# SSD scan of a hybrid diffusion backbone: pairwise decay sums by a matmul with a strict triangle, no clamp

**Trace summary.** How to read it: one execution, slowest core, us unless ns; L and a number is a source line. 1 busy time by engine, 2 the same in 40 slices (tenths; PEclk the granted TensorE clock), 3 DMA queues, 4 the chain that set the end, 5 groups by cost and what they waited for, 6 DMA issues and landing times. The chain is left out here.

```text
span 5059.3 us, 44902 instructions
## 1 busy us (share of the span) xinstructions
PE 4300.3 (85%) x14062; PEld 2155.0 (43%) x14062; DVE 2939.0 (58%) x6302; ACT 1826.0 (36%) x5212; POOL 1619.2 (32%) x1414
## 2 busy tenths in 40 slices
PE   5999778797888888888888888699878888888887
PEld 3665466543333333334333332355533334333332
DVE  2330299724666666666666665214646666666665
ACT  1110123202444444444444444104424444444443
POOL 0000165302444444444434443000024444444443
PEclk8999898898999999999999999899989999999999
DMA  4542000217999999999999999210179999999998
GB/s 188 198 166 94 24 1 1 108 58 291 419 420 420 419 418 411 419 415 413 418 413 416 419 411 411 105 50 2 59 287 420 420 418 419 416 411 417 414 417 352
DMA packets 218687, 1515.04 MB, mean 299 GB/s; under 512 B 25465, under 2 KB 26425, under 8 KB 47825
## 3 DMA queue, kind: packets, MB, share of 16 engines
q0 software_dynamic: 184320, 1342.26, 64.3%
q1 hardware_dynamic: 34128, 169.91, 8.8%
HBM read 1495.20 MB, written 16.88 MB: 299 GB/s over the span
## 5 line engine op out<-in xcount | busy, mean ns | idle before, releaser
L1058 PE MATMUL ps<-pe_ring,pe_diag 128*128 128x512 f32 x5120 | 2491.2, 623 | 485.5 <-ACT pe_diag L1126 478.2
L1013 POOL DMA_INDIRECT pe_ring<-in_peer_uv,pe_ids x1280 | 1393.1, 1088 | 2670.1 <-PE ps L1058 1740.5
L1268 DVE CUSTOM_DVE_ANT_0 pe_ring<-pe_ring,pe_h 128x1024 f32<-128x1024 f32 x1280 | 1568.8, 1226 | 1075.7 <-DMA pe_ring<-in_peer_uv,pe_ids 1075.7
L1058 PEld LDWEIGHTS ps<-pe_ring,pe_diag 128*128 128x128 f32 x5120 | 927.9, 194 | 1895.2 <-ACT pe_diag L1126 1067.5
L1118 ACT ACTIVATE pe_act<-pe_dot 128x1 f32<-128x1 f32 x1280 | 259.5, 203 | 1705.3 <-DVE pe_dot L1268 1703.4
L1126 ACT ACTIVATE pe_diag<-ident,pe_weight 128x128 f32<-128x128 f32 x1280 | 514.4, 402 | 41.9
L1122 ACT ACTIVATE pe_weight<-pe_act,pe_gates 128x1 f32<-128x1 f32 x1280 | 377.4, 295 | 47.2 <-ACT pe_act L1118 1.1
L1028 PE MATMUL ps<-pe_wq,pe_hT 128*128 128x256 f32 x1280 | 294.6, 384 | 1.6 <-ACT pe_hT L1143 1.6
L1028 PEld LDWEIGHTS ps<-pe_wq,pe_hT 128*128 128x128 f32 x1280 | 246.4, 193 | 68.1 <-issue 37.7
L371 PE MATMUL ps<-y 128*128 128x512 f32 (+1 forms) x768 | 256.0, 492 | 6.8 <-DMA y<-in_w_xbc 6.8
L539 ACT ACTIVATE sc_w<-sc_seg,sc_ncs 128x128 f32<-128x128 f32 x384 | 119.3, 390 | 242.3 <-DVE sc_seg L732 242.0
(11 more groups left out here) (214 smaller groups left out, 3796.5 us busy)
## 6 DMA issues: line engine op xcount, KB each, us to landing
ip_wz<-in_ada_w SPq DMA_DIRECT2D x20, 2048.0 KB, 7.5
pe_ring<-in_peer_uv,pe_ids POOLq DMA_INDIRECT x1280, 15.4
pe_wq<-in_peer_q_w SPq DMA_DIRECT2D x16, 1024.0 KB, 19.3
y<-in_w_xbc SPq DMA_DIRECT2D x24, 512.0 KB, 4.9
ada_w<-in_ada_w SPq DMA_DIRECT2D x4, 2048.0 KB, 13.6
ip_wz<-in_w_z SPq DMA_DIRECT2D x4, 2048.0 KB, 7.7
so_w<-in_ssd_out_w SPq DMA_DIRECT2D x4, 2048.0 KB, 17.5
ap_w<-in_w_qk SPq DMA_DIRECT2D x16, 512.0 KB, 3.5
```

The source lines that it names most:

```text
L1013: pool.indirect_dma_start(out=ring[:, n % SLOTS, :], out_offset=None, in_=ins[f"peer_uv{layer}"], in_offset=bass.IndirectOffsetOnAxis(ap=i ...
L1058: mm = nc.tensor.matmul(k.ps[:, 3 + 2 * (t % 2) + b, :], diag[:, n % NDIAG, :], ring[:, n % SLOTS, D + b * BANK:D + (b + 1) * BANK], start ...
L1268: V.tensor_tensor_reduce(out=ring[:, n % SLOTS, 0:D], in0=ring[:, n % SLOTS, 0:D], in1=h[:, t % 2, :], scale=1.0, scalar=0.0, op0=ALU.mult ...
```

**Old kernel.**

| what | value |
|---|---|
| time, median of 3 runs | 5065.1 us (5060.2 to 5065.76) |
| profiled execution, its own time | 5061.11 us |
| its span | 5059.3 us |
| mean granted TensorE clock | 0.953 |
| first and last start of an instruction of the scan's loop that writes sc_w | 613.3, 971 us |
| scan, 640 to 700 us: PE, DVE, ACT, POOL busy | 47.66, 58.75, 17.32, 38.94 us |
| scan, 880 to 940 us: PE, DVE, ACT, POOL busy | 52.05, 55.16, 21.30, 32.97 us |
| granted clock in those two stretches | 0.86, 0.91 |
| POOL in the scan: sc_w 96 times, sc_xdt 12 times, start of y 6 times | 145.3, 45.2, 23.5 us |

**Task.**

```python
def step(h, inp):
    cs = jnp.cumsum(dtc * a, axis=1)
    seg = cs[:, :, None] - cs[:, None, :]
    decay = jnp.exp(jnp.where(lower, seg, -jnp.inf))
    cb = jnp.einsum('bign,bjgn->bijg', cf, bf)
    w = cb[..., None] * decay * dtc[:, None]
    y = jnp.einsum('bijgr,bjgrp->bigrp', w, xf)
    y = y + jnp.einsum('bign,bgrpn->bigrp', cf, h) * jnp.exp(cs)[..., None]
    y = y + d[..., None].astype(jnp.float32) * xf
    w_end = jnp.exp(cs[:, -1:] - cs) * dtc
    h = jnp.exp(cs[:, -1])[..., None, None] * h + jnp.einsum('bjgr,bjgn,bjgrp->bgrpn', w_end, bf, xf)
```

**Patch.** The weights of the sums' matmul become a strict triangle (1 - tri, made once by VectorE), and its moving operand becomes the triangle times dt*a, built by ScalarE as four Copy instructions with a per-partition scale for each half group (`build`, three half groups ahead, four buffers). One matmul of 128x512 for each half group then leaves the pairwise sums in PSUM, and ScalarE takes the exponential of all 512 columns straight from there. The clamp, its SBUF tile and the negated sums are gone. The first step of each direction no longer scales, decays or adds a state that is zero: its state is copied from PSUM. x is weighed a group at a time instead of a step at a time, and semaphores stand in for VectorE's drains.

```diff
...
     nc, ins = k.nc, k.ins
     AHEAD = 2
     WS = 2 * (AHEAD + 1)
+    NB = 4
     with ExitStack() as ctx:
         sb = sbuf(ctx, nc)
...
-        ncs = sb("sc_ncs", [P, NT, DH])
+        strict = sb("sc_strict", [P, 2, P])
         xdt = sb("sc_xdt", [P, 2, DI])
-        xw = sb("sc_xw", [P, DI])
+        xw = sb("sc_xw", [P, GROUPS, BANK])
         cbm = sb("sc_cbm", [P, AHEAD + 1, P])
-        seg = sb("sc_seg", [P, 4, BANK])
+        dtri = sb("sc_dtri", [P, NB, BANK])
+        off = sb("sc_off", [P, BANK])
         w = sb("sc_w", [P, WS, BANK])
-        off = sb("sc_off", [P, BANK])
-        xdt_ready, xw_ready, zero_state = k.sem("sc_xdt_ready"), k.sem("sc_xw_ready"), k.sem("sc_zero_state")
+        xdt_ready, xw_ready = k.sem("sc_xdt_ready"), k.sem("sc_xw_ready")
         cb_full, cb_masked = k.sem("sc_cb_full"), k.sem("sc_cb_masked")
-        row_full, clamped, exped, weighed = k.sem("sc_row_full"), k.sem("sc_clamped"), k.sem("sc_exped"), k.sem("sc_weighed")
+        built, seg_full, exped, weighed = k.sem("sc_built"), k.sem("sc_seg_full"), k.sem("sc_exped"), k.sem("sc_weighed")
+        decayed, off_added = k.sem("sc_decayed"), k.sem("sc_off_added")
         steps = [(0, c) for c in (4, 5, 0, 1, 2, 3)] + [(1, c) for c in (5, 4, 3, 2, 1, 0)]
...
             nc.scalar.activation(a[:], a[:], ACT.Exp).then_inc(pre["decay"], 1)
             act.wait_ge(pre["absolute"], 1)
             nc.scalar.activation(tmp[1][:], tmp[0][:], ACT.Exp, scale=-1.0).then_inc(pre["exped"], 1)
+            def build(n):
+                (d, c), g = steps[n // 2 // GROUPS], n // 2 % GROUPS
+                if n >= NB:
+                    act.wait_ge(seg_full, n - NB + 1)
+                for r in range(4):
+                    h = d * HEADS + g * HPG + (n % 2) * 4 + r
+                    last = nc.scalar.activation(dtri[:, n % NB, r * P:(r + 1) * P], k.tri[:, d, :], ACT.Copy, scale=dta[:, c, h:h + 1])
+                last.then_inc(built, 1)
+            def exp_seg(n):
+                act.wait_ge(seg_full, n + 1)
+                if n >= WS:
+                    act.wait_ge(y_full, (n - WS) // 2 + 1)
+                nc.scalar.activation(w[:, n % WS, :], k.ps[:, n % 2, :], ACT.Exp).then_inc(exped, 1)
+            act.wait_ge(pre["dta"], 1)
+            for n in range(NB - 1):
+                build(n)
             act.wait_ge(pre["cs"], 1)
             nc.scalar.activation(flat(ecs), flat(cs), ACT.Exp)
             nc.scalar.activation(flat(wend), flat(wend), ACT.Exp)
             nc.scalar.activation(flat(etot), flat(etot), ACT.Exp).then_inc(pre["ecs"], 1)
-            for i, (d, c) in enumerate(steps):
-                for q in range(2 * GROUPS):
-                    n = i * 2 * GROUPS + q
-                    act.wait_ge(clamped, n + 1)
-                    if n >= WS:
-                        act.wait_ge(y_full, (n - WS) // 2 + 1)
-                    for r in range(4):
-                        h = d * HEADS + q * 4 + r
-                        last = nc.scalar.activation(w[:, n % WS, r * P:(r + 1) * P], seg[:, n % 4, r * P:(r + 1) * P], ACT.Exp,
-                                                    bias=ncs[:, c, h:h + 1])
-                    last.then_inc(exped, 1)
+            for n in range(2 * NG):
+                if n + NB - 1 < 2 * NG:
+                    build(n + NB - 1)
+                exp_seg(n)
         @block.gpsimd
         def _(pool):
...
             for o, m in ((0, k.tri[:, 0, :]), (1, k.tri[:, 1, :]), (2, k.ones[:])):
                 mm = nc.tensor.matmul(k.ps[:, o, 0:NT * DH], m, flat(dta), start=True, stop=True)
             mm.then_inc(pre["sums"], 1)
-            pe.wait_ge(pre["ready"], 1)
+            pe.wait_ge(pre["cs"], 1)
             def c_b(G):
...
                 nc.tensor.matmul(k.ps[:, 2, 0:P], bct[:, g, c * P:(c + 1) * P], bct[:, MB + g, c * P:(c + 1) * P],
                                  start=True, stop=True).then_inc(cb_full, 1)
-            def rows(n):
-                (d, c), g = steps[n // 2 // GROUPS], n // 2 % GROUPS
+            def seg_sums(n):
+                d = steps[n // 2 // GROUPS][0]
+                pe.wait_ge(built, n + 1)
                 if n >= 2:
-                    pe.wait_ge(clamped, n - 1)
-                for r in range(4):
-                    h = d * HEADS + g * HPG + (n % 2) * 4 + r
-                    mm = nc.tensor.matmul(k.ps[:, n % 2, r * P:(r + 1) * P], bcast(dta[:, c, h:h + 1], [P, P]), k.tri[:, d, :],
-                                          start=True, stop=True)
-                mm.then_inc(row_full, 1)
+                    pe.wait_ge(exped, n - 1)
+                nc.tensor.matmul(k.ps[:, n % 2, :], strict[:, d, :], dtri[:, n % NB, :], start=True, stop=True).then_inc(seg_full, 1)
             def y_of_state(G):
                 i, g = G // GROUPS, G % GROUPS
                 c = steps[i][1]
-                if G >= 1:
-                    pe.wait_ge(off_read, G)
                 if i in (0, NT):
-                    pe.wait_ge(zero_state, 1 + i // NT)
-                else:
-                    pe.wait_ge(s_read, G - GROUPS + 1)
+                    return
+                if i != 1 or g:
+                    pe.wait_ge(off_read, G - GROUPS * (1 + i // NT))
+                pe.wait_ge(s_read, G - GROUPS + 1)
                 nc.tensor.matmul(k.ps[:, 5, :], bct[:, MB + g, c * P:(c + 1) * P], state[:, g * BANK:(g + 1) * BANK],
                                  start=True, stop=True).then_inc(off_full, 1)
             def chunk_state(G):
                 i, g = G // GROUPS, G % GROUPS
                 c = steps[i][1]
-                pe.wait_ge(xw_ready, i + 1)
+                pe.wait_ge(xw_ready, G + 1)
                 if G >= 2:
                     pe.wait_ge(s_read, G - 1)
-                nc.tensor.matmul(k.ps[:, 6 + G % 2, :], xb[:, c, DI + g * P:DI + (g + 1) * P], xw[:, g * BANK:(g + 1) * BANK],
+                nc.tensor.matmul(k.ps[:, 6 + G % 2, :], xb[:, c, DI + g * P:DI + (g + 1) * P], xw[:, g, :],
                                  start=True, stop=True).then_inc(s_full, 1)
             def y_of_chunk(G):
...
                 if G >= 0:
                     y_of_state(G)
                 if F < NG:
-                    rows(2 * F)
+                    seg_sums(2 * F)
                 if G >= 0:
                     chunk_state(G)
                 if F < NG:
-                    rows(2 * F + 1)
+                    seg_sums(2 * F + 1)
                 if G >= 0:
                     y_of_chunk(G)
...
         def _(dve):
             dve.wait_ge(small_in, 32)
             v = flat(dt)
+            nc.vector.tensor_scalar(strict[:], k.tri[:], -1.0, 1.0, ALU.mult, ALU.add)
             nc.vector.scalar_tensor_tensor(out=tmp[0][:], in0=v, scalar=-1.0, in1=v, op0=ALU.mult, op1=ALU.max).then_inc(pre["absolute"], 1)
...
             nc.vector.tensor_copy(cs[:, :, HEADS:DH], sums[1][:, :, HEADS:DH])
             nc.vector.tensor_copy(etot[:], sums[2])
             dve.drain()
-            nc.vector.tensor_tensor(wend[:], etot[:], cs[:], ALU.subtract)
-            nc.vector.tensor_scalar(ncs[:], cs[:], -1.0, None, ALU.mult).then_inc(pre["cs"], 1)
+            nc.vector.tensor_tensor(wend[:], etot[:], cs[:], ALU.subtract).then_inc(pre["cs"], 1)
             dve.wait_ge(pre["cs"], 1)
             dve.wait_ge(pre["ecs"], 1)
-            nc.vector.tensor_tensor(wend[:], wend[:], dt[:], ALU.mult)
-            nc.vector.memset(state[:], 0.0).then_inc(zero_state, 1)
-            dve.drain()
-            dve.sem_inc(pre["ready"], 1)
+            nc.vector.tensor_tensor(wend[:], wend[:], dt[:], ALU.mult).then_inc(pre["ready"], 1)
             heads = lambda t: t.rearrange("p (h e) -> p h e", h=HPG)
-            def weigh_ends(i):
+            def weigh_end(G):
+                i, g = G // GROUPS, G % GROUPS
                 d, c = steps[i]
-                if i:
-                    dve.wait_ge(s_full, i * GROUPS)
-                nc.vector.tensor_tensor(xw[:].rearrange("p (h e) -> p h e", h=HEADS), xb[:, c, 0:DI].rearrange("p (h e) -> p h e", h=HEADS),
-                                        bcast(wend[:, c, d * HEADS:(d + 1) * HEADS].unsqueeze(2), [P, HEADS, HD]), ALU.mult).then_inc(xw_ready, 1)
-                if i == NT:
-                    dve.wait_ge(s_read, i * GROUPS)
-                    nc.vector.memset(state[:], 0.0).then_inc(zero_state, 1)
-                    dve.drain()
+                if G >= GROUPS:
+                    dve.wait_ge(s_full, G - GROUPS + 1)
+                h = d * HEADS + g * HPG
+                nc.vector.tensor_tensor(heads(xw[:, g, :]), heads(xb[:, c, g * BANK:(g + 1) * BANK]),
+                                        bcast(wend[:, c, h:h + HPG].unsqueeze(2), [P, HPG, HD]), ALU.mult).then_inc(xw_ready, 1)
+            def add_off(G):
+                i, g = G // GROUPS, G % GROUPS
+                d, c = steps[i]
+                dve.wait_ge(off_full, G - GROUPS * (1 + i // NT) + 1)
+                if i < NT:
```

(67 more changed lines are left out.)

**Effect.** Run time went down by 1.8%.

The changed kernel took 4972.04 us (median of 4 runs, 4970.69 to 4975.04) against 5063.87 us before on the same chip: a ratio of 0.982, 95% interval 0.9803 to 0.9837, so 91.8 us less. The range of the prediction ended at 4984.

A forecast was written before the change was run, and what follows sets the result against it. VectorE was taken to bound the scan, with GpSimd and TensorE limits close by: a loop of about 362 us falls to about 302, 60 saved, giving 5005 us, range 4984 to 5028.

The forecast's parts named there:

- VectorE bounds the scan: Scan loop: VectorE busy 58.75 of 60 us from 640 to 700 and 55.16 from 880 to 940, while TensorE has idle time.
- What goes from VectorE: Scan loop: clamps 65.5 us, first steps 25 to 30, memsets 3; some 90 us less if nothing else bound, leaving 272.
- GpSimd and VectorE hold each other up: Scan loop, both working from SBUF: a pair of GpSimd products took 4.54 us over a VectorE weighing, against 1.53 for one.
- floor near 280: Scan loop: GpSimd's 214 us stay and VectorE's SBUF-only work, about 75 us, must fit between: about 280 us.
- TensorE 5.6 to 6.4 us a group: Scan loop: TensorE keeps its columns, six matmul groups a turn; 265 to 305 us in all, clock 0.86 to 0.91 before.
- ScalarE near 4 us a group: Scan loop: ScalarE gains eight copies a group, about 2.47 us, and ends near 4 us: no limit.
- The reload of its table: Scan loop, ScalarE alternating Copy and Exp: 192 loads, 246 us, loop 425, kernel 5128; chance of over 0.2% slower 0.03.
- three limits that near: Scan loop: VectorE 272 us, GpSimd with VectorE about 280, TensorE 265 to 305; with in-order lists about 302 expected.
- the 60 forecast: Scan loop: expected saving of 60 us, from about 362 to about 302.
- All outside the scan stays: Kernel outside the scan loop: everything should stay as it is, no time gained or lost.

**Why the prediction was right in direction and too small.**

The cause of the 84.5 us that the scan lost (393.36 to 308.87 us) is VectorE: it was full before, and the change took work from it. The kernel after with two VectorE instructions of the clamp's cost put into each group, and the work of ScalarE and TensorE left as changed, took 36.8 us longer in the scan. The kernel before with the clamp gone and the sums from the strict triangle, and nothing else changed, took 48.2 us less. The kernel after with the decay and adds of the first steps put back, with their memsets and TensorE's products of the state, took 17.9 us longer. The kernel before with x weighed by groups took 7.1 us less. The last three add up to 73.2; the other 11.3 come with the parts being together or from the semaphores in place of VectorE's drains, and were not tried apart. A likely part, not shown by a run of its own: with the clamp gone and x still weighed by whole steps, VectorE's waits for TensorE's y grew from 10.6 to 23.9 us.

The steps of the prediction, one by one:

- **VectorE bounds the scan.** Right, before and, with its waits for GpSimd, after: it was busy for 25.45 us of a forward step of 25.45 and for 23.42 of a backward one of 23.42. TensorE's fewer weight loads are not the cause: the sums' matmul cut into four, with 576 more loads, moved the scan by 0.3 us.
- **What goes from VectorE: clamps of 65.5 us, 25 to 30 us of the first steps, 3 us of memsets, so that some 90 us would go if nothing else bound, down to a loop of 272.** Nearly right; the terms add to 94 to 98. The loop lost 76.5 us and the part ahead of it 8.0. Of the 8.0, the memset and its drain are about 2.3 us. The rest is the weighing of a whole step ahead of the first masking, 5.76 us long, which began with GpSimd's first wide instruction; the prediction had not seen this term.
- **GpSimd and VectorE hold each other up, and GpSimd's 214 us with about 75 us of VectorE's two-SBUF-input work make a floor near 280.** The mechanism is right, the size is luck. 214 and 75 make 289, not 280, and the loop took less, 283.8 us. The 214 are no undisturbed time either: they hold GpSimd's own waits, 1.53 us for a product that takes 1.27 when nothing holds it up. With undisturbed lengths (96 products of 1.27 us, 18 wide instructions of 3.61, 128 of VectorE's at 0.60) the sum is an estimate of 264 us, some 20 below the loop. By the step: 24.5 against 25.45 us forward, 21 against 23.42 backward. What shows the mechanism is a run: with the products a quarter as wide the scan lost another 27.6 us.
- **TensorE 5.6 to 6.4 us a group.** A little high: its turn is 5.44 us at full clock (808.47 to 813.91 us between two C-B matmuls). The clock did not stay at 0.86 to 0.91: from 640 to 700 us it was 0.97, with TensorE busy for 53.97 us of the 60 instead of 47.66. With the short products it was 1.00, busy 60.00 of 60 us.
- **ScalarE near 4 us a group.** Right: 57.2 us of exponentials and 121 us of copies are 3.7 us a group. The reload of its table, the way to 5128 us, did not happen: one load of 1.28 us in the stage, as before. The page "ScalarE: Activation LUTs" of the Trainium skill, section "Table sets: the hidden batching unit", says that copy is a cheap function which stands in every table set; the trace agrees.
- **With three limits that near, and in-order lists, a loop of about 302 us.** This is the step that failed: 22 us were put on the floor of 280 for friction between the engines, and the loop took 283.8 us. Nothing in the rows of before gave that surcharge a size. In its place the trace showed whole steps that are VectorE's own turns with its waits for GpSimd in them and nothing on top: 5.35 us a turn, and 7.37 with a wide instruction of GpSimd. Two and two of them are a forward step of 25.45 us, three and one a backward one of 23.42, and four turns of TensorE, 21.8 us, fit into either. Why TensorE's turns cost so little beside them is not shown by a run of its own; its sums run two groups ahead of its y, which gives the lists slack. The scan fell 24.5 us further than the 60 forecast: 16.5 of them in the loop and the 8.0 ahead of it.
- **All outside the scan stays.** True of the change, but of the 91.8 us between the two medians some 7 are not the scan's. The profile before holds a spell at a clock of 0.93 in the projection stage, and its scan begins 7.9 us later than that of the profile after; that the medians differ by the same spell is likely and not shown. Against other runs of the kernel before, the kernel after with its matmul in four pieces, of the same stage length, was 88.8 us faster.

**What to carry to other kernels.**

Do not add a surcharge for friction between engines to the highest limit unless a row shows it: here 22 us were added and the loop ended 18 us below the sum. One case does not make that a rule, and the floor it stood on was near by luck. A VectorE busy share of 100% can be a third waiting: compare the mean of an instruction with two SBUF inputs to that of one of the same size that reads PSUM. GpSimd's time and VectorE's two-input time, both undisturbed, add up to a lower bound, here 4 to 10% under the measured step. Work given to an engine in that state costs less than its length, because its waits shrink: here 36.8 us for 57.6. And a TensorE that reads busy for a whole step need not be what sets it: compare the step with TensorE's shortest turn.

**What the runs showed of the hardware.**

- An fp32 matmul of 512 columns and four of 128 with the same weights cost this scan the same: 309.14 against 308.87 us, with 768 instead of 192 records of weight loads. VectorE was full in the whole steps, so this alone does not say that TensorE's time was the same; its busy time in these matmuls was 107.4 us against 104.7.
- The wait shows on both sides. GpSimd's product takes 1.27 us when nothing holds it up and had a mean of 1.59 in the kernel after; its wide instruction of 3.61 us took 4.07 when it began while VectorE was in an add with two SBUF inputs (675.18 us, the add from 674.01 to 675.76).
- The clock granted to TensorE over the same work was 0.93 in one execution and 1.00 in another of the projection stage from 400 to 500 us, with PE busy 100.00 of 100 us in both. The stage behind it began 7.9 us apart in the two. It goes with the execution, not with the kernel's change: three of the experiments show 0.93 there and three 1.00.
